# Adding the expert outputs to the rows in memory by accumulating DMAs, instead of storing tiles and gathering them back

## The chip, the cores and the metric

The kernel runs on one core of a Trainium2 chip, in one launch. The metric is the device time of that launch in microseconds. Engines are named as the profile names them: PE (TensorE matmuls; PEld are its weight loads), DVE (VectorE), ACT (ScalarE), POOL (GpSimd) and SP (SyncE, which only issues DMAs). Each engine runs its own instruction list in order, and semaphores tie the lists together.

## The reference, cut to what matters

One layer of a decoder trunk over 1024 prompt rows and 64 sample rows of width 1024 in float32: token mixing, cross attention, and a hierarchical mixture of experts. Only the last one is touched:

```
t = rmsnorm(x, g_ffn)                       # rows x 1024
gates = top-2 experts (of 4) in the best group (of 4), softmax weights
a = silu(t @ w_gate[e]) * (t @ w_up[e]) * gates[..., e]     # 16 experts, 256 hidden
x = x + sum_e a @ w_down[e]
y = rmsnorm(x, g_final)
```

Every row is used by exactly two experts, so there are 2176 (row, expert) pairs. The rows are padded to 9 tiles of 128 (`NT` = 9).

## The kernel before, in words

Three blocks of the program matter. A block ends with all engines meeting.

**Routing** (`routing_block`). For each of the 9 row tiles it computes the normed rows `xs`, stores them to `h_rows` in memory (three buffers; DVE waits for an old store before it overwrites one, L1330), and computes the router's logits. A long chain of small DVE operations then ranks the pairs and gives each one a place in a list of tiles, 128 pairs to a tile, each tile of one expert. Three results matter here: `POS` (for each row the two places of its pairs, L1418 to L1420), `WT` (its two gate weights), and `IDX` (for each tile the 128 rows it takes). `IDX` comes from 18 matmuls of a placement matrix `big` with a matrix `A` of 18 x 32 columns (L1320), and is cast to integers as the block's last operation (L1452). Padding places in a tile point to row 0. While this goes on SP loads the first three experts' weights.

**Experts** (`experts_block`). There are up to 32 tiles; with these inputs 27 are run, for 16 experts: most experts have two tiles, some only one (from 914 to 987 us mostly single ones, so that new weights are needed nearly every step there). An expert's weights are three pieces of 1 MB, loaded by SP, rounded to a high part by ACT (L1552) and a low part by DVE (L1612). Every product is three matmuls of high and low parts. The order is written out by hand, one step per tile. In step s:

- PE: transpose the gathered rows of tile s+1 (`turn`, L1644, 8 transposes), then gate and up of tile s (24 matmuls), then down of tile s-1 (12 matmuls), then transpose a of tile s (`turn_a`, L1666).
- ACT: high part of x of tile s+1, silu of tile s, a piece of weights, high part of a of tile s (after `turn_a`), a second piece, then the two halves of y of tile s-1 out of PSUM (L1582, L1584), a third piece, and then it issues the store of y of tile s-1 to `y_rows` (L1588). A piece is only there when a new expert begins at tile s+2 (the first two) or s+1 (the third).
- DVE: the low parts, and silu(gate) times up (L1628).
- POOL: only the gathers of rows, `h_rows` to `xg` (L1534), one indirect DMA of 128 rows of 4 KB per tile. There are two buffers; the gather of tile j waits until the transposes of tile j-2 are done (L1533) and is needed by the transposes of tile j, the first thing of step j-1.

Call E(j) the end of the transposes of tile j. The gather of tile j+2 is issued at E(j). The copies of y of tile j end shortly after E(j+3), because down of tile j is in step j+1 and step j+2 begins with the transposes of tile j+3.

**Combine** (`combine_block`). After the last y has landed, for each of the 9 row tiles, POOL gathers two tiles from `y_rows` by `POS` (L1728), DVE multiplies each by its weight and adds it to `X` (L1758), ACT squares and sums (L1749), POOL computes the factor in two small operations (L1737, L1740), DVE scales (L1768), and SP stores the result (L1716). Three buffers.

The attention stage before also fills the unused end of `y_rows` from an input (L768) so that no place is undefined.

Of the kernel before, what the change touches and what calls it, by code (L numbers as in the profile page):

```python
# [15 lines left out]
P = 128  # L16
# [647 lines left out]
def attention_stage(nc, io, keep, base, x1_dram, kt_dram, vt_dram, y_dram):  # L664
# [34 lines left out]
    kv_ld, x_ld, fill_st = sem("kv_ld", 4), sem("x_ld", 3), sem("fill_st")  # L699
# [33 lines left out]
    def sp_program(sp):  # L733
# [409 lines left out]
def routing_buffers(nc, top, keep):  # L1143

    def sb(name, shape):
        nonlocal top
        top -= -(-int(np.prod(shape[1:])) * 4 // 64) * 64
        keep[name] = nc.alloc_sbuf_tensor_at("r_" + name, shape, F32, offset=top)
    sb("gffn", [P, D])
    sb("wr", [P, KC, NL2])  # L1150
    sb("brow", [1, NL2])
    sb("before", [P, P])
    sb("cst", [P, NCST])
    sb("tok", [P, 2, NT])
    keep["rc_ld"] = Sems(nc, keep["all"], "r")("c_ld")


def load_routing_buffers(sp, io, keep):
    consts = [(keep["gffn"][:, :], io["g_ffn"].to_broadcast([P, D])), (keep["wr"][:, :, :], io["w_r"]),
              (keep["brow"][:, :], io["b_r"]), (keep["before"][:, :], io["before"]),  # L1160
              (keep["cst"][:, :], io["cst"].to_broadcast([P, NCST])), (keep["tok"][:, :, :], io["tok"])]
# [12 lines left out]
def routing_block(nc, io, keep, h_dram):  # L1174

    with ExitStack() as ctx:
# [3 lines left out]
        POS, WT, IDX, TAB = (keep[n] for n in ("pos", "wt", "idx", "tab"))  # L1180
# [4 lines left out]
        gffn, wr, brow, before, cst, tok, c_ld = (keep[n] for n in ("gffn", "wr", "brow", "before", "cst", "tok", "rc_ld"))  # L1185
# [18 lines left out]
        rk, bk, fl, rr, tt, pf = (sb(n, [P, K2]) for n in ("rk", "bk", "fl", "rr", "tt", "pf"))  # L1204
        cmp8 = sb("cmp8", [P, K2, NTHR - 1])
        A = sb("A", [P, K2, NTILE])
# [20 lines left out]
        def _(sp):  # L1227
            for p in range(3):
                load_piece(sp, io, keep, 0, p)
            for n in range(NT):  # L1230
                sp.wait_ge(xs_ok, n + 1)
                sp.dma_start(h_dram[n * P:(n + 1) * P, :], xs[:, n % XB, :]).then_inc(h_st[n % XB], 16)
                if n in (4, NT - 1):
                    for p in range(3):
                        sp.wait_ge(keep["w_ld"][p], 16 if n == 4 else 32)
                        load_piece(sp, io, keep, 1 if n == 4 else 2, p)
            for b in range(XB):
                sp.wait_ge(h_st[b], 16 * len(range(b, NT, XB)))
# [43 lines left out]
        def _(pe):  # L1282
# [36 lines left out]
            for i in range(K2):  # L1319
                last = pe.matmul(ps[:, 5, 0:NTILE], big[:, i, :], A[:, i, :], start=(i == 0), stop=(i == K2 - 1))  # L1320
# [3 lines left out]
        def _(dve):  # L1324
            dve.wait_ge(c_ld, 16 * keep["routing_loads"])
            for n in range(NT):
                dve.wait_ge(r_ok, 2 * SQ0 + 2 * n + 2)
                if n >= XB:
                    dve.wait_ge(tr_ps, SQ0 + n - XB + 1)
                    dve.wait_ge(h_st[n % XB], 16 * (n // XB))  # L1330
# [76 lines left out]
            for k in range(2):  # L1407
# [8 lines left out]
            dve.scalar_tensor_tensor(out=rr[:, :], in0=fl[:, :], scalar=-float(P), in1=rk[:, :], op0=ALU.mult, op1=ALU.add)  # L1416
            then(v(tt[:, :], bk[:, :], fl[:, :], ALU.add))
# [6 lines left out]
            then(v(A[:, :, :], bcast(tt[:, :], NTILE), itile[:, 0:NTILE].rearrange("p (o n) -> p o n", o=1).to_broadcast(  # L1424
                [P, K2, NTILE]), ALU.is_equal))
            for k in range(2):
                last = v(A[:, k * NT:(k + 1) * NT, :], A[:, k * NT:(k + 1) * NT, :], bcast(tok[:, 0, :], NTILE), ALU.mult)
# [20 lines left out]
            then(v(tef[:, :], end[:, NE - 1:NE].to_broadcast([P, NTAB]), later, ALU.is_gt))  # L1448
            then(r(used[:, 0:2], tef[:, :].rearrange("p (t o) -> p o t", o=2), AX_X, ALU.add))
            then(dve.tensor_scalar(TAB[:, 4, NE:NE + 2], used[:, 0:2], 16.0, None, ALU.mult))  # L1450
            dve.wait_ge(idx_ps, 1)
            dve.tensor_copy(IDX[:, :], ps[:, 5, 0:NTILE])  # L1452
# [12 lines left out]
def experts_block(nc, io, keep, h_dram, y_dram):  # L1465
# [3 lines left out]
    with ExitStack() as ctx:  # L1469
# [5 lines left out]
        ps, ident, IDX, TAB = (keep[n] for n in ("ps", "ident", "idx", "tab"))  # L1475
# [5 lines left out]
        x_ld, y_st = sem("x_ld", 2), sem("y_st", 2)  # L1481
# [26 lines left out]

        def tile_steps(eng, emit):
# [17 lines left out]

        @block.gpsimd
        def _(pool):
# [6 lines left out]
            for j in range(NTILE):  # L1536
                if j <= MIN_TILES:
                    fetch(j)
                else:
                    with pool.If(started(pool, j - 1) >= 1):  # L1540
                        fetch(j)

        @block.scalar
        def _(act):
# [20 lines left out]
            def step(s, like):  # L1565
# [20 lines left out]
                if like >= 1:  # L1586
                    act.wait_ge(y_ok, 2 * s)
# [3 lines left out]
            count = end(act, NE - 1)  # L1591
            stores = [act.value_load(TAB[0:1, 4, NE + par:NE + par + 1], min_val=16, max_val=8 * NTILE) for par in range(2)]
            done = [tail(act, 1 + h) for h in range(2)]
            act.wait_ge(y_st[0], stores[0])
            for h in range(2):
                act.wait_ge(dn_ps, done[h])
                act.copy(y[:, 0, h * 512:(h + 1) * 512], ps[:, 4 + h, :]).then_inc(y_ok, 1)
            act.wait_ge(y_ok, done[1])
            act.dma_start(y_dram[ds((count - 1) * P, P), :], y[:, 0, :]).then_inc(y_st[0], 16)
            act.wait_ge(y_st[0], stores[0] + 16)  # L1600
            act.wait_ge(y_st[1], stores[1])
            act.copy(sg[0:1, 0:1], ident[0:1, 0:1])

        @block.vector
        def _(dve):
# [29 lines left out]
            tile_steps(dve, step)  # L1635

# [54 lines left out]
def combine_block(nc, io, keep, y_dram):  # L1691

    with ExitStack() as ctx:  # L1693
        sem = Sems(nc, keep["all"], "c")
        sb = lambda n, s, d=F32: ctx.enter_context(nc.sbuf_tensor("c_" + n, s, d))
        X, POS, WT, nhalf = (keep[n] for n in ("x", "pos", "wt", "nhalf"))
        NBF = 3
        gf = sb("gf", [P, D])
        o = sb("o", [P, NBF, D])
        yg = sb("yg", [P, NBF, 2, D])  # L1700
        junk = sb("junk", [P, D], BF16)
        st = sb("st", [P, 4 * NT])
        g_ld, y_ld, o_st = sem("g_ld"), sem("y_ld", NBF), sem("o_st", NBF)
        x0_ok, x_ok, o_ok = (sem(n) for n in ("x0_ok", "x_ok", "o_ok"))

        sq_ok, r_ok = (keep["front"][n] for n in ("sq_ok", "r_ok"))
        SQ0 = MC + 3 * NT
        block = ctx.enter_context(nc.Block())

        @block.sync  # L1710
        def _(sp):
            sp.dma_start(gf[:, :], io["g_final"].to_broadcast([P, D])).then_inc(g_ld, 16)
            for t in range(NT):
                sp.wait_ge(o_ok, t + 1)
                if t < TS:
                    sp.dma_start(io["y_p"][t * P:(t + 1) * P, :], o[:, t % NBF, :]).then_inc(o_st[t % NBF], 16)  # L1716
                else:
                    sp.dma_start(io["y_s"], o[0:ROWS_S, t % NBF, :]).then_inc(o_st[t % NBF], 16)
            for b in range(NBF):
                sp.wait_ge(o_st[b], 16 * len(range(b, NT, NBF)))  # L1720

        @block.gpsimd
        def _(pool):
            def fetch(t):
                if t >= NBF:
                    pool.wait_ge(x_ok, t - NBF + 1)
                for k in range(2):
                    pool.indirect_dma_start(yg[:, t % NBF, k, :], None, y_dram[:, :],  # L1728
                                            bass.IndirectOffsetOnAxis(ap=POS[:, k * NT + t:k * NT + t + 1], axis=0)
                                            ).then_inc(y_ld[t % NBF], 16)  # L1730
            fetch(0)
            fetch(1)
            for n in range(NT):
                if n + 2 < NT:
                    fetch(n + 2)
                pool.wait_ge(sq_ok, SQ0 + n + 1)
                pool.tensor_scalar(st[:, 4 * n + 1:4 * n + 2], st[:, 4 * n:4 * n + 1], 1.0 / D, EPS, ALU.mult,  # L1737
                                   ALU.add).then_inc(r_ok, 1)
                pool.wait_ge(r_ok, 2 * SQ0 + 2 * n + 1)
                pool.tensor_tensor(st[:, 4 * n + 2:4 * n + 3], st[:, 4 * n + 1:4 * n + 2], nhalf[:, :],  # L1740
                                   ALU.pow).then_inc(r_ok, 1)

        @block.scalar
        def _(act):
            for t in range(NT):
# [172 lines left out]
```

## Time and profile before

| | us |
|---|---|
| median of 3 runs (lowest to highest) | 1098.05 (1095.61 to 1098.14) |
| the profiled execution's own time | 1098.19 |
| its span in the profile | 1095.2 |
| PE busy | 942.9 (86%) |
| DVE busy | 431.8 (39%) |
| ACT busy | 368.5 (34%) |
| POOL busy | 128.2 (12%) |
| router and placement, to the first gather | about 684 to 753 |
| experts | about 753 to 1036 |
| combine | about 1036 to 1095.2 |

How to read it: "busy" is the time in which an engine runs counted instructions; PE's granted clock is given as a share of full speed (1.00 is 2.4 GHz, 0.50 is 1.2 GHz). The DMA share is the mean busy share of the core's 16 DMA engines. All times in the rows are from the start of the span.

### The profile page before, as it was taken

How to read it: one execution, taken by the hardware profiler on the slowest of the kernel's cores; microseconds unless marked ns; L12 is line 12 of the kernel's file. 1: busy time of each engine (PE TensorE's matmuls, PEld its weight loads, DVE VectorE, ACT ScalarE, POOL GpSimd, SP SyncE). 2: the span in 40 equal slices, each digit the busy share in tenths (PEclk: the TensorE clock that was granted, in tenths of full speed). 3: DMA queues.
4: the chain of work that ended last, by engine and by line, in shares of the span. 5: the costliest groups of instructions: out<-in, count | busy, mean ns of one | idle time of the engine just before them, and what ended most of it. 6: DMA issues, size and time to landing. Idle time of an engine off the chain costs nothing. (4 is left out here: it accounts for less than half of the span.)

```text
span 1095.2 us, 13978 instructions
## 1 busy us (share of the span) xinstructions
PE 942.9 (86%) x4765; PEld 763.4 (70%) x4765; DVE 431.8 (39%) x524; ACT 368.5 (34%) x544; POOL 128.2 (12%) x157
## 2 busy tenths in 40 slices
PE   6996999999999996897999998835999999999600
PEld 5785888888888683456888886624788887778400
DVE  4673121211111242322322222356455658685056
ACT  6762111212021032123211211613556567675212
POOL 0011000000001000000100000401111112211074
PEclk8998999999999998998999999875999999999855
DMA  9881100111107497582000000941487878984186
GB/s 384 324 289 59 48 22 18 39 39 39 39 20 267 166 358 284 213 307 77 1 1 1 29 1 3 342 174 58 174 300 264 292 280 306 349 332 148 64 277 246
DMA packets 37693, 181.64 MB, mean 166 GB/s; under 512 B 4299, under 2 KB 8779, under 8 KB 26970
## 3 DMA queue, kind: packets, MB, share of 16 engines
q1 hardware_dynamic: 26866, 141.83, 35.0%
q0 software_dynamic: 6864, 24.68, 7.2%
q10 hardware_dynamic: 3888, 14.16, 3.2%
q8 instruction: 44, 0.72, 0.3%
q14 instruction: 31, 0.25, 0.1%
HBM read 147.85 MB, written 40.78 MB: 172 GB/s over the span
## 5 line engine op out<-in xcount | busy, mean ns | idle before, releaser
L1612 DVE TENSOR_TENSOR Wl<-raw,Wh x48 | 109.9, 2292 | 73.2 <-ACT Wh L1552 73.2
L1552 ACT CAST Wh<-raw x48 | 91.6, 1911 | 55.3 <-issue 53.6
L1459 PE MATMUL ps<-Wh,e_xTh 128*128 x216 | 87.2, 404 | 4.0 <-issue 3.4
L550 PE MATMUL ps<-f_win_h,f_hTh 128*128 128x512 f32 x216 | 85.9, 398 | 0.6 <-DVE f_hTl L442 0.6
L1461 PE MATMUL ps<-Wh,e_xTl 128*128 x216 | 84.7, 392 | 0.0
L1460 PE MATMUL ps<-Wl,e_xTh 128*128 x216 | 84.6, 392 | 0.0
L552 PE MATMUL ps<-f_win_l,f_hTh 128*128 128x512 f32 x216 | 84.3, 390 | 0.0
L551 PE MATMUL ps<-f_win_h,f_hTl 128*128 128x512 f32 x216 | 84.1, 389 | 0.0
L1534 POOL DMA_INDIRECT e_xg<-h_rows,idx x28 | 46.2, 1652 | 247.7 <-PE ps L1644 199.3
L1459 PE MATMUL ps<-t_WKh,t_hTh 128*128 128x512 f32 x128 | 51.7, 404 | 6.2 <-ACT t_E L810 6.2
L1459 PE MATMUL ps<-f_rg_h,f_cTh 128*128 128x512 f32 x144 | 56.7, 394 | 0.0
L1461 PE MATMUL ps<-f_rg_h,f_cTl 128*128 128x512 f32 x144 | 56.2, 390 | 0.0
L1460 PE MATMUL ps<-f_rg_l,f_cTh 128*128 128x512 f32 x144 | 56.2, 390 | 0.0
L1459 PE MATMUL ps<-t_VWh,t_pTh 128*128 128x512 f32 x128 | 50.4, 394 | 2.4 <-DVE t_pTl L960 2.4
L1461 PE MATMUL ps<-t_WKh,t_hTl 128*128 128x512 f32 x128 | 50.8, 397 | 0.0
L1460 PE MATMUL ps<-t_WKl,t_hTh 128*128 128x512 f32 x128 | 50.8, 397 | 0.0
L1459 PEld LDWEIGHTS ps<-Wh,e_xTh 128*128 128x128 f32 x216 | 40.8, 189 | 14.0 <-issue 6.2
L1460 PE MATMUL ps<-t_VWl,t_pTh 128*128 128x512 f32 x128 | 49.8, 389 | 0.0
L1461 PE MATMUL ps<-t_VWh,t_pTl 128*128 128x512 f32 x128 | 49.8, 389 | 0.0
L1459 PE MATMUL ps<-Wh,e_aTh 128*128 (+1 forms) x108 | 43.1, 399 | 5.3 <-issue 5.3
L550 PEld LDWEIGHTS ps<-f_win_h,f_hTh 128*128 128x128 f32 x216 | 40.6, 188 | 8.8 <-DVE f_hTl L442 0.9
L1461 PEld LDWEIGHTS ps<-Wh,e_xTl 128*128 128x128 f32 x216 | 40.7, 188 | 8.7
(302 smaller groups left out, 1812.7 us busy)
## 6 DMA issues: line engine op xcount, KB each, us to landing
raw<-in_w_e SPq DMA_DIRECT2D x48, 1024.0 KB, 6.7
y_rows<-e_y ACTq DMA_DIRECT2D x27, 512.0 KB, 5.6
t_ring<-in_kc SPq DMA_DIRECT2D x8, 1024.0 KB, 17.5
t_ring<-in_vc SPq DMA_DIRECT2D x8, 1024.0 KB, 8.6
f_win_raw<-in_w_in SPq DMA_DIRECT2D x3, 2048.0 KB, 22.6
f_xin<-in_x SPq DMA_DIRECT2D x9, 512.0 KB, 3.6
x_rows<-f_xin SPq DMA_DIRECT2D x9, 512.0 KB, 2.6
y_rows<-in_x SPq DMA_DIRECT2D x1, 4608.0 KB, 17.2
```

Of the source, the lines that this page charges most:

```text
L550: pe.matmul(ps[:, bank, :], hTh[:, c, :], win_h[i][:, c, :], start=(c == 0), stop=False)
L551: pe.matmul(ps[:, bank, :], hTl[:, c, :], win_h[i][:, c, :], start=False, stop=False)
L552: last = pe.matmul(ps[:, bank, :], hTh[:, c, :], win_l[i][:, c, :], start=False, stop=(c == KC - 1))
L1459: pe.matmul(out, xh, wh, start=(n == 0), stop=False)
L1460: pe.matmul(out, xh, wl, start=False, stop=False)
L1461: last = pe.matmul(out, xl, wh, start=False, stop=(n == len(pairs) - 1))
L1534: pool.indirect_dma_start(xg[:, j % 2, :], None, h_dram[:, :], bass.IndirectOffsetOnAxis(ap=IDX[:, j:j + 1], axis=0)).then_inc(x_ld[j % 2] ...
L1552: act.copy(Wh[q][:, ds(off, PIECE)], raw[q][:, ds(off, PIECE)]).then_inc(hi_ok[q], 1)
L1612: dve.tensor_tensor(Wl[q][:, ds(off, PIECE)], raw[q][:, ds(off, PIECE)], Wh[q][:, ds(off, PIECE)].bitcast(F32), ALU.subtract).then_inc(lo_ ...
```

## The change: what it does

- `y_rows` is gone. A table `acc_rows` in memory first receives the rows of x after attention: ten stores of 512 KB that SP issues at the end of routing (nine row tiles, and one more of scratch rows for padding).
- Routing computes, besides `IDX`, a gate weight for each place of each tile (`GATE`): `A` gets twice the columns (18 x 64). Row numbers are kept plus one, so that a padding place is seen as 0 and sent to a scratch row of its own. `POS` is gone. `idx_last` is the index column of the last tile. Some six small DVE operations stand behind the matmuls instead of one. One more `h_rows` store of 512 KB gives the scratch rows defined data.
- In the experts, DVE multiplies by the gate weight in the operation that multiplies silu(gate) by up. ACT no longer issues stores of y. POOL issues, per tile, an indirect DMA with `compute_op=add` that adds y of tile s-1 to the rows in `acc_rows`. It waits for y and for the previous add to have landed. In POOL's list it stands behind the gather of tile s+2, and ahead of the gather of tile s+3.
- The last tile's y is written into `X`'s last tile as a buffer, added the same way, and then SP loads all nine tiles of `acc_rows` back into `X`, ACT squares and sums each, POOL computes the factors in four groups (tile 0; 1 and 2; 3 to 5; 6 to 8), DVE scales in place and SP stores. The combine block and its meeting of engines are gone.
- The fill of `y_rows` in the attention stage (4.6 MB) and its wait on SP are gone.

```
 attention, SP:
-        for lo in range(MIN_TILES, NTILE, NT):
-            n = min(NT, NTILE - lo) * P
-            sp.dma_start(y_dram[lo * P:lo * P + n, :], io["x"][0:n, :]).then_inc(fill_st, 16)
-        sp.wait_ge(fill_st, 16 * -(-(NTILE - MIN_TILES) // NT))
 routing, SP:
+                if n == 0:
+                    sp.dma_start(h_dram[NT * P:NT * P + P, :], xs[:, n % XB, :]).then_inc(h_st[n % XB], 16)
...
+            for n in range(NT + 1):
+                sp.dma_start(acc_dram[n * P:(n + 1) * P, :], X[:, n % NT, :]).then_inc(keep["acc_st"], 16)
 routing, DVE (xs waits for both stores of buffer 0):
-                    dve.wait_ge(h_st[n % XB], 16 * (n // XB))
+                    dve.wait_ge(h_st[n % XB], 16 * (n // XB + (n % XB == 0)))
 routing, DVE and PE:
-            then(dve.scalar_tensor_tensor(out=pf[:, :], in0=tt[:, :], scalar=float(P), in1=rr[:, :], op0=ALU.mult,
-                                          op1=ALU.add))
-            then(dve.tensor_copy(POS[:, :], pf[:, :]))
...
             for k in range(2):
-                last = v(A[:, k * NT:(k + 1) * NT, :], A[:, k * NT:(k + 1) * NT, :], bcast(tok[:, 0, :], NTILE), ALU.mult)
+                own = slice(k * NT, (k + 1) * NT)
+                then(v(A[:, own, 0, :], A[:, own, 1, :], bcast(tok[:, 0, :], NTILE), ALU.mult))
+                last = v(A[:, own, 1, :], A[:, own, 1, :], bcast(WTr[:, k, :], NTILE), ALU.mult)
...
-                last = pe.matmul(ps[:, 5, 0:NTILE], big[:, i, :], A[:, i, :], start=(i == 0), stop=(i == K2 - 1))
+                last = pe.matmul(ps[:, 5, 0:2 * NTILE], big[:, i, :], A[:, i, :, :].rearrange("p a n -> p (a n)"),
+                                 start=(i == 0), stop=(i == K2 - 1))
...
-            dve.tensor_copy(IDX[:, :], ps[:, 5, 0:NTILE])
+            dve.tensor_copy(GATE[:, :], ps[:, 5, NTILE:2 * NTILE])
+            then(dve.tensor_scalar(none[:, :], ps[:, 5, 0:NTILE], 0.0, pad[:, :], ALU.is_equal, ALU.mult))
+            then(dve.scalar_tensor_tensor(out=none[:, :], in0=none[:, :], scalar=-1.0, in1=ps[:, 5, 0:NTILE], op0=ALU.add,
+                                          op1=ALU.add))
+            then(dve.tensor_copy(IDX[:, :], none[:, :]))
+            then(v(none[:, :], none[:, :], last_tile[:, :], ALU.mult))
+            then(r(used[:, 0:1], none[:, :], AX_X, ALU.add))
+            dve.tensor_copy(keep["idx_last"][:, :], used[:, 0:1])
 experts, POOL:
+            def add(j):
+                pool.wait_ge(y_ok, 2 * j + 2)
+                pool.wait_ge(*((y_st, 16 * j) if j else (acc_st, 16 * (NT + 1))))
+                pool.indirect_dma_start(acc_dram[:, :], bass.IndirectOffsetOnAxis(ap=IDX[:, j:j + 1], axis=0), y[:, j % 2, :],
+                                        None, compute_op=ALU.add).then_inc(y_st, 16)
+            fetch(0)
+            fetch(1)
+            with ExitStack() as maybe:
+                for s in range(NTILE):
+                    if s >= MIN_TILES:
+                        maybe.enter_context(pool.If(started(pool, s) >= 1))
+                    if s + 1 < MIN_TILES:
+                        fetch(s + 2)
+                    elif s + 2 < NTILE:
+                        with pool.If(started(pool, s + 1) >= 1):
+                            fetch(s + 2)
+                    if s >= 1:
+                        add(s - 1)
+            every, but_one = tail(pool, 2), sums(pool, 1)
+            pool.wait_ge(y_st, but_one)
+            pool.tensor_tensor(mark[:, 0:1], nhalf[:, :], nhalf[:, :], ALU.add)
+            pool.wait_ge(y_ok, every)
+            pool.tensor_tensor(mark[:, 1:2], nhalf[:, :], nhalf[:, :], ALU.add).then_inc(mark_ok, 1)
+            pool.wait_ge(mark_ok, 1)
+            pool.indirect_dma_start(acc_dram[:, :], bass.IndirectOffsetOnAxis(ap=keep["idx_last"][:, 0:1], axis=0), y_last,
+                                    None, compute_op=ALU.add).then_inc(y_st, 16)
 experts, ACT:
-                        act.wait_ge(y_st[par], 8 * (s - 1 - par))
+                        act.wait_ge(y_st, 16 * (s - 2))
...
-                    act.dma_start(y_dram[ds((s - 1) * P, P), :], y[:, par, :]).then_inc(y_st[par], 16)
 experts, DVE:
-                dve.tensor_tensor(sg[:, :], sg[:, :], ps[:, 2 + like % 2, FE:2 * FE], ALU.mult).then_inc(a_ok, 1)
+                dve.scalar_tensor_tensor(out=sg[:, :], in0=sg[:, :], scalar=GATE[:, ds(s, 1)],
+                                         in1=ps[:, 2 + like % 2, FE:2 * FE], op0=ALU.mult, op1=ALU.mult).then_inc(a_ok, 1)
 experts, SP, at the end:
+            sp.wait_ge(gu_ps, end(sp, NE - RING))
+            sp.dma_start(gf[:, :], io["g_final"].to_broadcast([P, D])).then_inc(g_ld, 16)
+            sp.wait_ge(y_st, sums(sp, 0))
+            for t in range(NT):
+                sp.dma_start(X[:, t, :], acc_dram[t * P:(t + 1) * P, :]).then_inc(r_ld[t][0], 16)
+            for t in range(NT):
+                sp.wait_ge(o_ok, t + 1)
+                if t < TS:
+                    sp.dma_start(io["y_p"][t * P:(t + 1) * P, :], X[:, t, :]).then_inc(o_st[t % 3], 16)
+                else:
+                    sp.dma_start(io["y_s"], X[0:ROWS_S, t, :]).then_inc(o_st[t % 3], 16)
```

## Rows read from the trace of the kernel before

**Rows 1.** Windows: stretch and length; PE, PEld, DVE, ACT, POOL busy; clock; DMA share; GB/s.
```profile
739.00:753.00 14.00, 7.89 (x36) 7.76 (x36) 10.05 (x29) 0.00 (x0) 0.00 (x0) 0.50 0.00 1
...
783.00:914.00 131.00, 131.00 (x648) 109.76 (x647) 75.29 (x63) 79.49 (x93) 24.19 (x15) 1.00 0.82 282
914.00:987.00 73.00, 67.12 (x320) 53.71 (x318) 53.53 (x40) 51.07 (x54) 12.55 (x8) 1.00 0.91 334
...
1029.00:1036.00 7.00, 5.46 (x12) 3.81 (x12) 0.00 (x0) 1.17 (x2) 0.00 (x0) 0.53 0.01 4
1036.00:1095.20 59.20, 0.00 (x0) 0.00 (x0) 33.90 (x27) 10.53 (x19) 33.09 (x36) 0.53 0.74 253
```

**Rows 2.** Timeline, POOL, 846 to 860: start, length, engine, line, what; idle before.
```profile
848.39 2.43 POOL L1534 DMA_INDIRECT e_xg<-h_rows,idx  x1 [8.36 <-PE ps L1644]
857.69 0.94 POOL L1534 DMA_INDIRECT e_xg<-h_rows,idx  x1 [6.87 <-PE ps L1644]
```

**Rows 3.** Timeline, ACT, 844 to 860: the second piece and the last halves of y.
```profile
848.88 1.91 ACT L1552 CAST Wh<-raw  x1 [1.05 <-issue]
...
851.17 0.59 ACT L1584 COPY e_y<-ps 128x512 f32<-128x512 f32 x1
...
857.84 0.59 ACT L1584 COPY e_y<-ps 128x512 f32<-128x512 f32 x1
```

**Rows 4.** Line L1534 (gathers) in 753-783, 783-914, 914-987: durations ns; issue to landing.
```profile
L1534 POOL DMA_INDIRECT e_xg<-h_rows,idx x5: 936/1123/1837, 753.5 to 773.2; - x5
DMA to landing us min/median/max: 4.3/4.6/5.2
...
L1534 POOL DMA_INDIRECT e_xg<-h_rows,idx x15: 936/2417/2717, 783.2 to 913.6; - x15
DMA to landing us min/median/max: 6.3/7.2/8.4
...
L1534 POOL DMA_INDIRECT e_xg<-h_rows,idx x8: 936/1712/2472, 913.6 to 986.8; - x8
DMA to landing us min/median/max: 6.3/9.3/11.8
```

**Rows 5.** Line L1170 (weight pieces, 1 MB each) in 846 to 856, the same columns.
```profile
L1170 SPq DMA_DIRECT2D raw<-in_w_e x3: 328/328/328, 847.1 to 854.6; - x3
...
DMA to landing us min/median/max: 4.8/6.1/8.4
```

**Rows 6.** Timeline, all engines: PE after its last pause, the last y.
```profile
1029.55 0.77 PE L1459 MATMUL ps<-Wh,e_aTh 128*128 128x512 f32 x1 [5.26 <-issue]
...
1035.05 0.59 ACT L1597 COPY e_y<-ps 128x512 f32<-128x512 f32 x1 [1.92 <-PE ps L1461]
```

**Rows 7.** Line L1728 (combine's first six gathers), then the timeline of the last tile.
```profile
L1728 POOL DMA_INDIRECT c_yg<-y_rows,pos x6: 933/937/937, 1039.6 to 1045.8; - x6
...
DMA to landing us min/median/max: 5.3/6.2/6.4
...
1088.40 1.06 ACT L1749 ACTIVATE c_junk<-x 128x1024 bf16<-128x1024 f32 x1 [5.59 <-DVE x L1758]
...
1089.64 0.19 POOL L1737 TENSOR_SCALAR c_st<-c_st 128x1 f32<-128x1 f32 x1 [5.33 <-ACT c_junk L1749]
...
1090.49 1.29 DVE L1768 SCALAR_TENSOR_TENSOR c_o<-x,c_st,c_gf 128x1024 f32<-128x1024 f32 x1 [0.93 <-POOL c_st L1740]
```

**Rows 8.** Timeline 716 to 760 (placement's end), and a wait of 684 to 753.
```profile
743.41 0.83 DVE L1427 TENSOR_TENSOR r_A<-r_A,r_tok 128x288 f32<-128x288 f32 x2
...
744.29 7.89 PE L1320 MATMUL ps<-r_A,r_big 128*128 128x32 f32 x36 [13.07 <-DVE r_A L1427]
...
752.29 0.19 DVE L1452 CAST idx<-ps 128x32 int32<-128x32 f32 x1 [2.81 <-PE ps L1320]
...
DVE r_xs L1331 <- DMA h_rows<-r_xs: 15.7, 2, 10.2
```

**Rows 9.** The page's DMA issues: what, engine, count, KB each, us to landing.
```profile
f_xin<-in_x SPq DMA_DIRECT2D x9, 512.0 KB, 3.6
```

More of the change, by code:

```diff
@@ L1154, in routing_buffers @@
     sb("tok", [P, 2, NT])
+    sb("pad", [P, 1])
     keep["rc_ld"] = Sems(nc, keep["all"], "r")("c_ld")
@@ L1179, in routing_block @@
         X, ps, ident, nhalf = keep["x"], keep["ps"], keep["ident"], keep["nhalf"]
-        POS, WT, IDX, TAB = (keep[n] for n in ("pos", "wt", "idx", "tab"))
+        WT, IDX, TAB, GATE = (keep[n] for n in ("wt", "idx", "tab", "gate"))
         K2 = 2 * NT
@@ L1184, in routing_block @@
         BT = lambda n: slice(6, 8) if n % 2 else slice(0, 2)
-        gffn, wr, brow, before, cst, tok, c_ld = (keep[n] for n in ("gffn", "wr", "brow", "before", "cst", "tok", "rc_ld"))
+        gffn, wr, brow, before, cst, tok, pad, c_ld = (keep[n] for n in ("gffn", "wr", "brow", "before", "cst", "tok", "pad",
+                                                                          "rc_ld"))
         ones = sb("ones", [P, P])
@@ L1473, in at @@
             return nc.alloc_sbuf_tensor_at("e_" + n, s, d, offset=keep["base"] + int(kb * KB))
-        ps, ident, IDX, TAB = (keep[n] for n in ("ps", "ident", "idx", "tab"))
+        ps, ident, IDX, TAB, GATE, X, st = (keep[n] for n in ("ps", "ident", "idx", "tab", "gate", "x", "ast"))
         Wh, Wl, raw, w_ld = keep["Wh"], keep["Wl"], keep["raw"], keep["w_ld"]
@@ L1480, in experts_block @@
         sg = at("sg", [P, FE], 178)
-        x_ld, y_st = sem("x_ld", 2), sem("y_st", 2)
+        nhalf = keep["nhalf"]
+        y_last, junk, gf = X[:, TS, :], at("junk", [P, D], 144, BF16), at("gf", [P, D], 8)
+        mark = at("mark", [P, 2], 148)
+        x_ld, y_st, acc_st = sem("x_ld", 2), sem("y_st"), keep["acc_st"]
+        r_ld = [(q, 16 * NE) for q in w_ld] + keep["attention_ld"]
+        (g_ld, G0), (o_st, O0) = (keep["front"]["c_ld"], 16), (keep["front"]["x1_st"], 16 * NT // 3)
+        mark_ok, o_ok = sem("mark_ok"), sem("o_ok")
+        sq_ok, r_ok = (keep["front"][n] for n in ("sq_ok", "r_ok"))
+        SQ0 = MC + 3 * NT
+        FACTORS = (0, 1, 3, 6)
         hi_ok, lo_ok = sem("hi_ok", 3), sem("lo_ok", 3)
@@ new lines, in _ @@
+            stat = st[:, :].rearrange("p (t f) -> p f t", f=4)
+            for g, t in enumerate(FACTORS):
+                upto = (FACTORS + (NT,))[g + 1]
+                pool.wait_ge(sq_ok, SQ0 + upto)
+                pool.tensor_scalar(stat[:, 1, t:upto], stat[:, 0, t:upto], 1.0 / D, EPS, ALU.mult, ALU.add).then_inc(r_ok, 1)
+                pool.wait_ge(r_ok, 2 * SQ0 + 2 * g + 1)
+                pool.tensor_tensor(stat[:, 2, t:upto], stat[:, 1, t:upto], nhalf[:, :].to_broadcast([P, upto - t]),
+                                   ALU.pow).then_inc(r_ok, 1)
@@ L1635, in _ @@
             tile_steps(dve, step)
+            dve.wait_ge(g_ld, G0 + 16)
+            for t in range(NT):
+                if t in FACTORS:
+                    dve.wait_ge(r_ok, 2 * SQ0 + 2 * FACTORS.index(t) + 2)
+                dve.scalar_tensor_tensor(out=X[:, t, :], in0=X[:, t, :], scalar=st[:, 4 * t + 2:4 * t + 3],
+                                         in1=gf[:, :], op0=ALU.mult, op1=ALU.mult).then_inc(o_ok, 1)
         @block.tensor
@@ L1688, in _ @@
             down(NTILE - 1, NE, (NE - 1) % RING * PIECE, end(pe, NE - 1), [tail(pe, 0)] * 2)
[L1691 to L1745, printed above, removed]
-                act.wait_ge(x_ok, t + 1)
-                if t:
-                    act.wait_ge(sq_ok, SQ0 + t)
-                act.activation(junk[:, :], X[:, t, :], ACT.Square, accum_out=st[:, 4 * t:4 * t + 1]).then_inc(sq_ok, 1)
-        @block.vector
-        def _(dve):
-            def add(t):
-                for k in range(2):
-                    dve.wait_ge(y_ld[t % NBF], 32 * (t // NBF + 1))
-                    if k:
-                        dve.wait_ge(x0_ok, t + 1)
-                    dve.scalar_tensor_tensor(out=X[:, t, :], in0=yg[:, t % NBF, k, :], scalar=WT[:, k, t:t + 1],
-                                             in1=X[:, t, :], op0=ALU.mult, op1=ALU.add).then_inc(x_ok if k else x0_ok, 1)
-            add(0)
-            dve.wait_ge(g_ld, 16)
-            for t in range(NT):
-                if t + 1 < NT:
-                    add(t + 1)
-                dve.wait_ge(r_ok, 2 * SQ0 + 2 * t + 2)
-                if t >= NBF:
-                    dve.wait_ge(o_st[t % NBF], 16 * (t // NBF))
-                dve.scalar_tensor_tensor(out=o[:, t % NBF, :], in0=X[:, t, :], scalar=st[:, 4 * t + 2:4 * t + 3],
-                                         in1=gf[:, :], op0=ALU.mult, op1=ALU.mult).then_inc(o_ok, 1)
```

74 lines of the change are left out of this document (37 added, 37 removed).

## The prediction

> **What bounds the kernel now.** I read the windows by stage first. In the experts' double-tile stretch PE is busy for all of 131 us at full clock, and in the single-tile stretch for 67 of 73 us [rows 1]. So a step there costs what PE needs, unless something PE waits for comes later. The timeline of POOL gives the length of a step: the gather's starts 848.39 and 857.69 are the ends of the transposes of tiles 10 and 11, 9.30 us apart [rows 2]. In the combine PE does nothing for 59.2 us and the DMA engines run at 0.74 [rows 1]: this is a chain of gather, add, square, factor, scale, at the end of everything. So the change takes work out of a stage in which PE is idle and hangs it into the stage in which PE has no slack. The question is whether the gathers there stay early enough.
>
> **Part 1, the tail (gain).** Let Z = 1035.64, the end of the last copy of y [rows 6]. Before, the span ends at Z + 59.6. After:
>
> - POOL's mark and its semaphore, 0.5, then the last add. No row shows an accumulating DMA. Nearest rows: gathers of the same bytes, 4.3 when quiet, 6.4 in the combine's queue, up to 11.8 [rows 4, 7]. I take 6.4, as it also has to read what it adds to: Z + 6.9.
> - SP issues nine loads of 512 KB, 4.72 MB. Full rate is 334/0.91 = 367 GB/s [rows 1], so 12.9 us of transfer; one load takes 3.6 us, of which 1.4 is transfer [rows 9]. The last lands at Z + 6.9 + 2.2 + 12.9 = Z + 22. The squares (1.24 each, 1088.40 to 1089.64 [rows 7]) keep up with loads that come every 1.43 us.
> - Last group: square 1.24, factor 0.85 (1089.64 to 1090.49), three scalings of 1.28: Z + 28. The last store and the end of the program took 3.4 us behind the last scaling (1091.78 to 1095.2): Z + 31.5.
> - But the stores stand behind the loads in one queue: 4.72 MB in and 4.45 MB out at 367 GB/s are 25 us from Z + 8, and with 2.2 for the last landing Z + 35. I take this later one. Gain: 59.6 - 35 = **24.6 us** (bounds 18, if the add takes 11.8, and 30, if it takes 4.3 and the queue doesn't bind).
>
> **Part 2, routing (loss).** `pf` and `POS` go: 0.4 us. Two more multiplications of A of 0.42 each [rows 8], with the waits between them: +0.9. The 36 passes of 219 ns [rows 8] get 64 columns instead of 32; the weight loads alone fill 7.76 of their 7.89 us [rows 1], so nothing if these bind, and +7.9 if every pass doubled; I take +0.5, near the end that the loads speak for. Behind the matmuls six more small operations of 0.19 and a semaphore, 0.22 each [rows 8]: +1.3. The extra `h_rows` store lies on a path: DVE already waited 15.7 us for two of these stores [rows 8], and now waits for both stores of buffer 0: 0.52 MB at 367 GB/s is +1.4. Together 0.9 - 0.4 + 0.5 + 1.3 + 1.4 = **+3.7 us** (2 to 11). The ten stores to `acc_rows` fall in a stretch without transfers (placement, share 0.00 [rows 1]) and are only waited for by the first add, so nothing. The fill that goes had nobody waiting for it: nothing. The wider DVE multiplication by the gate: the same 256 elements, and PE has its down matmuls between: nothing.
>
> **Part 3, the gathers in the experts (loss, and the step that decides).** Before, the gather of tile j+2 starts at E(j), so it has 9.3 + 8.26 = 17.6 us until the transposes that need it. After, POOL's list is gather s+2, add s-1, gather s+3. So the gather of tile j+4 is queued behind the add of tile j, which waits for y of tile j; y is complete only after E(j+3), and the transposes of tile j+4 are due at E(j+3) + 9.30 - 1.04 = E(j+3) + 8.26. All of add issue, gather issue and landing must fit in there.
>
> With rows: E(10) = 848.39, the transposes of tile 11 are due at 856.65. y of tile 7 is complete at 851.76, because ACT has a piece of weights (1.91) before it [rows 3]. The add's issue 851.83 to 852.8 (0.94, the short form of rows 2), 0.3 between two issues, gather from 853.1. In this stretch gathers land in 6.3 to 8.4, median 7.2; quiet ones in 4.3 to 5.2 [rows 4]. The new place coincides with two of the three weight pieces (issued up to 854.6 [rows 5]); the gather at 857.69, which also meets these two, landed in 7.6. I take 7.5. Ahead of the gather in POOL's queue lies the add. Bounds: nothing (they overlap), and a whole landing of 6.4. The six combine gathers, issued each 1.24 us, landed in 5.3 to 6.4 [rows 7], so one transfer holds its follower up little; an add moves its bytes twice, two such pitches, one of which passes during the gather's own issue: I take 1.2. Landing at 861.8, **5.1 us late**.
>
> In the other parity y is complete at 858.43, 0.74 after E(11) (no piece before it [rows 3]); the gather lands some 10 us later at 868.4, when the transposes would be due at 861.8 + 9.3 = 871.1: no stall. And y of tile 9 isn't earlier for any of this, since it hangs on PE's step. So the cost is 5.1 us per two steps.
>
> - Turns 4 to 17 (double-tile stretch): 7 pairs x 5.1 = 36.
> - Turns 18 to 24: E from 913.6 to 986.8, 20.9 us a pair, each with pieces before y, landings with a mean of 9.1 (8 gathers, median 9.3 [rows 4]). A pair now takes 9.3 + 4.4 (transposes of a to y) + 1.3 + 9.1 + 1.2 = 25.3: +4.4 x 3.5 = 15.
> - The last three: no pieces left, +2.
> - PE's clock: after the one pause of 5.26 us in the experts it ran at the lower level, 1.2 GHz, for the 12 matmuls that followed (0.53 granted over the window, 5.46 us for them [rows 1, 6], where the 24 + 12 matmuls and 10 transposes of a whole step take 9.3). Pauses of 5.1 are of that size; 0 to 2.5 us per pair, I take 1: +7.
>
> Sum **+60 us** (bounds of this mechanism 30 and 92: gather 6.3 with nothing for the add and no clock; gather 8.4, 2.5 for the add, 2.5 for the clock). The add doesn't gate itself: it has 6.9 us or more until the next y, about its own landing. ACT loses an issue of 0.34 per step, but that isn't late today.
>
> The Trainium skill ("DMA: Bandwidth & Descriptors", section "Issuing engines are not separate DMA queues") says that DMAs of all issuers run on the same 16 engines and interleave. The trace agrees: landings rise from 4.6 to 7.2 and 9.3 as the share rises [rows 1, 4]. It speaks against this change, as does "Collectives: The Full Stack" (section "The bandwidth ceiling"), by which an adding transfer needs two source reads and is slower for that; no run here shows it yet. By it the add would occupy its queue twice as long as a gather; by the first page's fit of 2 us plus bytes at 436 GB/s a gather would land in 3.2, an estimate below any row here.
>
> **Sum.** 60 + 3.7 - 24.6 = +39 on the profiled execution's 1098.19: 1137. The median of the runs, 1098.05, gives the same.
>
> **Rivals.**
>
> - *The gather is as quick as the quiet ones* (4.7, add rides free). Then it is 1.2 late, 7 x 1.2 = 8, nothing in the single stretch: 8 + 3.7 - 24.6 = -13: **1085**, faster. For: the 6.3 ones had an issue of 2.4 us, so 3.9 behind it. Against: no gather in 783 to 987 landed under 6.3, and the share of 0.82 to 0.91 rises by 0.5 MB read per tile. Break-even is a landing near 5.8 with the add's hold included. Chance 0.15.
> - *The add holds the queue:* the gather's data starts only when the add has landed. 851.83 + 6.4 + 3.7 + 2.6 (loaded against quiet) = 864.5, 7.9 late: 55, + 26 in the single stretch, + 3, and longer pauses bring the clock down each time, 10.5 pairs x 2.5 = 26: +110 + 3.7 - 24.6: **1187**. For: an accumulating transfer is on no row and must read and write memory. Against: six queued gathers overlapped well [rows 7]. Chance 0.20.
> - *The tail gives little* (last add 12, stores and loads slow one another): 10 less gain: **1147**. Chance 0.05; inside the range.
>
> **How the numbers follow.** Forecast 0.60 with its own range 1107 to 1169. With the rivals the range is 1090 to 1185. No change means within 0.3%, about 3 us, what a measurement of this kernel can tell. Faster: nearly all of the first rival and nothing else, 0.14. Same 0.02, slower 0.84.
>
> **What would show it.** PE idle before the transposes (`turn`) with a DMA into `e_xg` as releaser, about 5 us at every second tile; the experts' stage 55 to 65 us longer; POOL's gathers each starting 1.2 us behind an add; clock under 1.00 in parts of 783 to 987. The tail from the last y to the end about 35 us. Wrong if gathers behind adds land under 6 us, or if steps stay 9.3 us.

## The result and the profile after

| | before | changed |
|---|---|---|
| median, us | 1098.1 (1095.6 to 1098.6, 4 runs) | 1180.8 (1177.6 to 1186.6, 4 runs) |
| ratio | 1 | 1.076 [1.072, 1.081] |
| profiled span, us | 1095.2 | 1184.9 |

The change costs 83 us where 39 were forecast. By stage, from the start of the first gather and the end of the last copy of y, in the profiled executions (the changed kernel's was the slowest of its four, 1186.6 us, so the stages add up to 90):

| stage | before | changed | forecast | measured |
|---|---|---|---|---|
| to the first gather | 753.5 | 757.4 | +3.7 | +4.0 |
| experts (first gather to last y) | 282.2 | 393.7 | +60 | **+111.5** |
| last y to the end | 59.6 | 33.8 | -24.6 | -25.8 |

The windows of the changed kernel (columns as in [rows 1]) show an expert stage in which neither PE nor the DMA engines are full, at a clock of 0.85 where it was 1.00, and a tail of 34 us:

```profile
788.00:965.00 177.00, 124.70 (x550) 102.68 (x548) 67.74 (x55) 68.75 (x80) 39.02 (x26) 0.85 0.62 184
965.00:1110.00 145.00, 109.73 (x472) 89.41 (x471) 71.40 (x53) 70.00 (x74) 34.83 (x20) 0.86 0.69 214
...
1151.00:1184.90 33.90, 0.00 (x0) 0.00 (x0) 11.12 (x9) 10.48 (x19) 5.51 (x10) 0.54 0.81 286
```

The waits from 787 to 1110 (engine and line, what it waited for, us, times, longest) name the releaser: PE's transposes wait for the gather, POOL waits for y and for the add before.

```profile
POOL acc_rows L1587 <- ACT e_y L1663: 192.0, 15, 18.9
PE ps L1723 <- DMA e_xg<-h_rows,idx: 84.3, 12, 8.9
POOL acc_rows L1587 <- DMA acc_rows<-e_y,idx: 49.1, 6, 8.8
```

One pair of tiles, from POOL's timeline (it answers to [rows 2]):

```profile
830.72 2.66 POOL L1587 DMA_INDIRECT acc_rows<-e_y,idx  x1 [18.91 <-ACT e_y L1663]
833.69 0.98 POOL L1580 DMA_INDIRECT e_xg<-h_rows,idx  x1 [0.30 <-issue]
843.31 1.58 POOL L1587 DMA_INDIRECT acc_rows<-e_y,idx  x1 [8.64 <-DMA acc_rows<-e_y,idx]
845.20 0.98 POOL L1580 DMA_INDIRECT e_xg<-h_rows,idx  x1 [0.30 <-issue]
```

From the timeline of all engines in the same pair: the last half of y, the DVE subtraction that runs beside the add's issue, and PE before and behind its pause.

```profile
829.63 2.29 DVE L1684 TENSOR_TENSOR Wl<-raw,Wh  x1 [0.32 <-ACT Wh L1631]
829.87 0.58 ACT L1663 COPY e_y<-ps 128x512 f32<-128x512 f32 x1
...
835.15 0.38 PE L1745 MATMUL ps<-ident,e_sg 128*128 128x128 f32 x2
...
844.19 1.97 PE L1723 MATMUL ps<-ident,e_xg 128*128 128x128 f32 x8 [8.66 <-DMA e_xg<-h_rows,idx]
...
856.21 1.04 PE L1723 MATMUL ps<-ident,e_xg 128*128 128x128 f32 x8
```

and the landings of that add and that gather (the lines of L1587 and L1580 in windows of 2 us):

```profile
L1587 POOL DMA_INDIRECT acc_rows<-e_y,idx x1: 2662/2662/2662, 830.7 to 830.7; - x1
DMA to landing us min/median/max: 11.8/11.8/11.8
...
L1580 POOL DMA_INDIRECT e_xg<-h_rows,idx x1: 980/980/980, 833.7 to 833.7; - x1
DMA to landing us min/median/max: 10.5/10.5/10.5
```

What moved meanwhile, from the DMA view of three windows, 833 to 836.5, 836.5 to 841.9 and 842 to 844.2: queue, packets, MB, share of the 16 engines' time. q1 is the queue of SP's transfers (here the weights), q0 that of POOL's; an add and a gather move 0.52 MB each.

```profile
q1 hardware_dynamic: 104, 0.85, 84.9%
...
q1 hardware_dynamic: 158, 1.16, 54.0%
q0 software_dynamic: 139, 0.53, 48.8%
...
q0 software_dynamic: 143, 0.52, 57.3%
```

Read it in order. y is complete at 830.45; the add is issued in 2.66 us; the gather behind it starts at 833.69 and lands at 844.2, 8.66 us after PE wanted it. In POOL's queue nothing moves up to 836.5, while the first weight piece does; then the add's half MB moves beside the second piece, up to about 841.9; the gather's half MB moves only behind it. So the gather is issued 3.0 us behind the add's start, but its data waits for the add's. It landed 1.6 us after the add here; in all the traces with adds, POOL's DMAs of this stage landed in the order of their issue, and a gather issued while an add was in flight never landed less than 1.0 us after it. The step behind the pause lasts from 844.19 to 856.21, 12.0 us instead of 9.3. The next gather (845.20) is in time. The pattern repeats: pauses of 7.8, 8.7, 8.7, 8.7, 8.9, 8.5, 8.8, 8.0, 8.6 and 6.3 us at the transposes of tiles 5, 7, ..., 23, together 83 us of the 111.5; the ten steps behind them are 20 us longer in all than the same steps before.

### The profile page after: what moved, and what is told of

It is laid out like the page before. It is cut to its first block and busy times, and to the rows that moved or that the text cites. A ratio compares the mean times of both kernels' runs of the same rounds, so it can differ in the third digit from the quotient of the medians.

```text
span 1184.9 us, 13989 instructions
## 1 busy us (share of the span) xinstructions
PE 970.2 (82%) x4765; PEld 784.3 (66%) x4765; DVE 413.5 (35%) x514; ACT 367.9 (31%) x543; POOL 141.5 (12%) x158
## 5 line engine op out<-in xcount | busy, mean ns | idle before, releaser
L1684 DVE TENSOR_TENSOR Wl<-raw,Wh x48 | 109.9, 2292 | 80.6 <-ACT Wh L1631 80.6
L1723 PE MATMUL ps<-ident,e_xg 128*128 128x128 f32 x224 | 41.0, 344 | 96.5 <-DMA e_xg<-h_rows,idx 94.0
L1723 PEld LDWEIGHTS ps<-ident,e_xg 128*128 128x128 f32 x224 | 33.7, 178 | 100.1 <-DMA e_xg<-h_rows,idx 97.3
L1474 PE MATMUL ps<-Wh,e_xTh 128*128 x216 | 95.7, 443 | 1.7 <-issue 1.7
L1475 PE MATMUL ps<-Wl,e_xTh 128*128 x216 | 91.1, 422 | 0.0
L1476 PE MATMUL ps<-Wh,e_xTl 128*128 x216 | 90.6, 419 | 0.0
L1587 POOL DMA_INDIRECT acc_rows<-e_y,idx x26 | 56.7, 2183 | 283.0 <-ACT e_y L1663 216.0
L1474 PEld LDWEIGHTS ps<-Wh,e_xTh 128*128 128x128 f32 x216 | 45.6, 211 | 13.3 <-issue 3.3
L1476 PEld LDWEIGHTS ps<-Wh,e_xTl 128*128 128x128 f32 x216 | 44.7, 207 | 10.6
L1475 PEld LDWEIGHTS ps<-Wl,e_xTh 128*128 128x128 f32 x216 | 45.6, 211 | 9.1
## 6 DMA issues: line engine op xcount, KB each, us to landing
h_rows<-r_xs SPq DMA_DIRECT2D x10, 512.0 KB, 10.5
```

Of the source, the lines that this page charges most:

```text
L1474: pe.matmul(out, xh, wh, start=(n == 0), stop=False)
L1475: pe.matmul(out, xh, wl, start=False, stop=False)
L1476: last = pe.matmul(out, xl, wh, start=False, stop=(n == len(pairs) - 1))
L1587: pool.indirect_dma_start(acc_dram[:, :], bass.IndirectOffsetOnAxis(ap=IDX[:, j:j + 1], axis=0), y[:, j % 2, :], None, compute_op=ALU.add) ...
L1684: dve.tensor_tensor(Wl[q][:, ds(off, PIECE)], raw[q][:, ds(off, PIECE)], Wh[q][:, ds(off, PIECE)].bitcast(F32), ALU.subtract).then_inc(lo_ ...
L1723: last = pe.transpose(ps[:, c // 4, c % 4 * P:(c % 4 + 1) * P], xg[:, like % 2, c * P:(c + 1) * P], ident[:, :])
```

## The experiments

Each kernel was run beside the kernel before on the same chip. Times are medians; the ratio is to the kernel before, which ran at 1097.3 us beside experiments 1 to 4, at 1093.9 beside 5 to 8 and at 1096.7 beside 9, so differences between experiments of different groups are good to some 4 us. Stages are those of one profiled execution each.

**1. The gather ahead of the add.**

```
-            fetch(0)
-            fetch(1)
+            for j in range(4):
+                fetch(j)
...
-                    if s + 1 < MIN_TILES:
-                        fetch(s + 2)
+                    if s + 3 < MIN_TILES:
+                        fetch(s + 4)
...
                     if s >= 1:
                         add(s - 1)
```

> POOL's list is changed so that the gather of tile s+4 stands ahead of the add of tile s-1 (the changed kernel: gather s+2, add s-1, gather s+3). Nothing else moves, all adds stay. Theory 'queue position' (the gather is late because it stands behind the wait for y and the add): PE's waits for gathers (91 us in the changed kernel) fall under 10, the experts' stage comes back to about 285 to 295 us (394 in the changed kernel, 282 before), and the time is 1075 to 1090. Rival 'bandwidth' (the adds' reading and writing fills the DMA engines, wherever they stand): PE still waits 50 us or more, 1130 to 1175.

Measured: **1078.4 us**, 0.981 [0.978, 0.985]: faster than both kernels, with an expert stage of 289.7 us, as the theory had it. Its POOL timeline and its window of the double-tile stretch:

```profile
852.38 2.89 POOL L1587 DMA_INDIRECT acc_rows<-e_y,idx  x1 [8.50 <-DMA acc_rows<-e_y,idx]
855.57 2.05 POOL L1580 DMA_INDIRECT e_xg<-h_rows,idx  x1 [0.30 <-issue]
860.72 1.59 POOL L1587 DMA_INDIRECT acc_rows<-e_y,idx  x1 [3.09 <-DMA acc_rows<-e_y,idx]
```

```profile
787.00:918.00 131.00, 130.96 (x647) 109.58 (x646) 75.38 (x63) 78.58 (x93) 49.31 (x28) 1.00 0.92 274
```

PE is busy for all of 131 us again, at full clock, with the same adds in the same stage. Gathers here take no less time than before (5.6 to 11.3 from 787 to 991, median 8.5); they have 17 us for it again instead of 8. The place in POOL's list carries 102 us. Refuted is the rival that the adds' traffic fills the DMA engines wherever they stand: the DMA share is higher (0.92) in the fast kernel than in the slow one (0.62). That is a mean over a stage: inside the changed kernel's pauses the engines are full (the windows above), and experiment 6 prices that.

**2. No adds, the wait kept.**

```
-                pool.indirect_dma_start(acc_dram[:, :], ..., y[:, j % 2, :], None, compute_op=ALU.add).then_inc(y_st, 16)
+                pool.tensor_tensor(marks[:, j:j + 1], nhalf[:, :], nhalf[:, :], ALU.add).then_inc(n_st, 16)
```

> The changed kernel with the 26 adds of the expert stage left out: POOL still waits for y, then does one tiny operation in place of the accumulating DMA; only the last tile's add is done, so the sum of the experts is left out. It separates the wait from the add. Theory 'the add carries most of it' (its issue of 2.7 us and the time it holds the queue): the gather starts at y + 0.4 us and lands in about 7.5, 3 us late per pair of tiles instead of 8.7: experts' stage 310 to 325 us, 1100 to 1115. Rival 'the wait and the collision with the weights carry it' (the gather meets two or three weight pieces and needs 10.4 us whoever is ahead): 6 us late per pair, stage 345 to 370, 1135 to 1160.

Measured: **1137.0 us**, 1.035. Pauses of mostly 4.4 to 5.2 us remain, one per pair (47 us in 11), and the step behind a pause still takes about 11.8. So the wait alone, with the weight pieces it runs into, costs 59 us over the first experiment, and the adds the other 44. The rival's number came, but not its mechanism: the gather landed in 8.4 (the one issued at 847.0), not 10.4. The stand-in operation's 1.39 us and 0.9 more of landing than the theory's 7.5 make the pause 5 us instead of 3, and the slow step comes on top.

**3. Plain stores in place of adds.**

```
-                                        None, compute_op=ALU.add).then_inc(y_st, 16)
+                                        None).then_inc(y_st, 16)
```

> The changed kernel with the adds of the expert stage as plain indirect stores to the same rows (no read of the destination, no addition; the sum of the experts is left out). Theory 'adding is what is expensive' (second read): landings of these DMAs fall from 11.8 and 6.2 to about 8.5 and 5, gathers behind them from 10.4 to about 8, 1135 to 1155. Rival 'any 512 KB at this place costs the same': 1170 to 1182.

Measured: **1162.5 us**, 1.059: between both forecasts. A store instead of an add gives 18 us of the 44; the other 26 are there with a plain store of the same 512 KB. Its lines, and the changed kernel's of the same stretch, 783 to 1000:

```profile
L1587 POOL DMA_INDIRECT acc_rows<-e_y,idx x16: 978/2044/2055, 786.4 to 994.3; - x16
DMA to landing us min/median/max: 3.9/6.4/8.8
```

```profile
L1587 POOL DMA_INDIRECT acc_rows<-e_y,idx x15: 1581/1947/2677, 788.7 to 992.9; - x15
DMA to landing us min/median/max: 5.9/7.1/12.0
```

The quickest differ by 2.0 us (3.9 and 5.9), of which 0.6 is POOL's issue (0.98 and 1.58). The maxima stand at different places; at the same place, the six with a pause behind them from 820 to 985, the stores landed in 6.3 to 7.2 us and the adds in 11.8 to 12.0, and the gathers behind them in 9.0 to 10.0 and 10.3 to 10.7.

**4. The kernel before with late gathers.**

```
+                if j >= 4:
+                    pool.wait_ge(y_ok, 2 * (j - 4) + 2)
```

> The kernel before, with the one addition that the gather of tile j also waits until y of tile j-4 is complete, as it does in the changed kernel; stores of y stay plain and on ACT's queue. No gain in the tail. Theory 'the add carries most of it': gather at y + 0.1, landing 7.5, 2.7 us late per pair: 1125 to 1135. Rival 'wait and weights carry it': gathers land in about 10, 5.5 us late and a slower clock behind: 1160 to 1180.

Measured: **1140.6 us**, 1.039, +43. Neither forecast: the gathers that PE waited for landed mostly in 5.3 to 7.5 us, two in 9.1 and 9.9, and the steps behind were slow all the same. The wait alone slows the kernel before too. PE's pauses are only 25.6 us in 11; another 14 are in the steps behind them: behind a pause of 2.16 us the step from 847.25 to 860.52 took 13.3 us.

**5. Wait, then gather, then add.**

```
+                    pool.wait_ge(y_ok, 2 * s)
                     fetch(s + 3)
                     add(s - 1)
```

> The changed kernel with one exchange: the gather of tile j+4 still waits for y of tile j, but stands ahead of the add of tile j instead of behind it. All adds stay. It separates the wait from standing behind the add. In the changed kernel PE pauses 8.7 us per pair of tiles, with adds left out 5.0 (of which 1.4 is the stand-in operation). Theory 'wait and add each carry about half': pause 3 to 5 us per pair, each with 2.5 us of slow clock behind it, 1120 to 1140. Rival 'the adds load the DMA engines wherever they stand': pause over 6 us, 1155 to 1175.

Measured: **1128.1 us**, 1.031, within the theory's range; pauses 34 us in 12, of 0.4 to 6.6. The exchange of two neighbours in POOL's list is worth 53 us; the wait, with all adds present, is worth the other 50 down to the first experiment.

**6. Small weight pieces.**

```
-                    load_piece(sp, io, keep, n, p)
+                    at = n % RING * FC * D
+                    sp.dma_start(keep["raw"][p][:, at:at + 64], io["w_e"][n * P:(n + 1) * P, p * FC * D:p * FC * D + 64]
+                                 ).then_inc(w_ld[p], 16)
```

> The changed kernel, but from the fourth expert on a weight piece is a DMA of 32 KB instead of 1 MB; ACT and DVE round two tiles of x in place of the weights (same shapes and times), so the experts' weights are left out. Theory 'collision with the weight pieces makes the add 11.8 us and the gather behind it 10.4 us long': they fall to about 6.2 and 6, the pause per pair from 8.7 to about 4.5, the slow clock behind it stays: 1120 to 1145. Rival 'the add is long by itself where DVE runs beside it': landings stay over 9, 1165 to 1180.

Measured: **1130.3 us**, 1.033, within the theory's range. All landings shrink; add and gather from 783 to 1000:

```profile
L1589 POOL DMA_INDIRECT acc_rows<-e_y,idx x18: 1580/2650/2676, 781.6 to 993.3; - x18
DMA to landing us min/median/max: 5.9/7.0/7.5
...
L1582 POOL DMA_INDIRECT e_xg<-h_rows,idx x18: 980/990/3021, 783.6 to 996.3; - x18
DMA to landing us min/median/max: 5.4/6.0/6.6
```

Pauses are 42 us in 13, most of about 4. So of the 8.7 some 4.5 are the collision with the two weight pieces that SP issues about 2 us after y is complete (832.6 and 833.6 in the changed kernel). Without a collision an add takes 5.9 to 7.5 and a gather behind it 6.0, where one with nothing ahead took 4.2 to 4.9 (experiment 2, every second one). POOL's issue of 2.65 stays: the collision isn't what makes it long.

**7 and 9. PE kept busy through the pause**, with 60 and with 84 transposes.

```
+                if like in range(5, 24, 2):
+                    for _ in range(60):
+                        pe.transpose(ps[:, 7, 0:P], ident[:, :], ident[:, :])
                 pe.wait_ge(x_ld[like % 2], 8 * (j - like % 2) + 16)
```

> The changed kernel, with 60 extra transposes of the identity into an unused PSUM bank (about 7.8 us at full clock) on PE ahead of the transposes of tiles 5, 7, ..., 23, the ones that wait 8.7 us for their gather. It keeps PE busy through most of the pause. Theory 'each pause also costs 2.7 us of slow clock afterwards' (the step behind a pause takes 12.0 us, the other 9.4): these steps fall to about 9.5, ten times 2.5: 1150 to 1160. Rival 'the step behind the pause is long for another reason': 1178 to 1190.

> As the run with 60 extra transposes ahead of the transposes of tiles 5, 7, ..., 23, but with 84. The 60 took 6.7 us and left a pause of 2.7 us, and in its trace the clock still went to 0.50 behind it for about 3 us, so it gained 6 us only. 84 take 9.4 us and leave no pause (they end up to 0.7 us after the gather's landing). Theory 'the slow clock behind the pause costs 2.5 us per pair': the step behind it takes 9.3 to 9.6 instead of 12.0, the granted clock is 1.00 in the stage, ten pairs: 1155 to 1165. Rival 'the clock goes down for another reason than the pause': steps stay at 11.5 to 12, 1175 to 1190.

Measured: **1174.6** and **1173.4 us**, ratios 1.074 [1.066, 1.081] and 1.070 [1.062, 1.078], both short of the forecast. These intervals overlap the changed kernel's [1.072, 1.081], so that the time fell at all is not shown; what is shown are the steps and the clock. With 60, a pause of 2.7 us was left and the clock fell behind it. With 84:

```profile
863.34 9.33 PE L1721 MATMUL ps<-ident 128*128 128x128 f32 x84
873.46 1.09 PE L1726 MATMUL ps<-ident,e_xg 128*128 128x128 f32 x8 [0.78 <-DMA e_xg<-h_rows,idx]
876.42 0.49 PE L1474 MATMUL ps<-Wh,e_xTh 128*128 x1 [1.87 <-issue]
```

Nine of the ten steps behind took 9.3 to 10.2 us, 9.9 on the mean, instead of 11.9 in the changed kernel (one, above, with pauses of 0.8 and 1.9, took 13.1), and the clock of the stage was 0.99. So the slow step is the clock's, by some 2 us per pair; part of the rest is that PE, once through the transposes, stands for another 0.3 to 0.6 us, once 1.9, before the next matmul ("issue"; in the lines above, 876.42 with 1.87). Two things in the trace eat what the steps gain: the 84 take 0.7 more than the old pause, and the gathers behind adds landed in 10.9 instead of 10.5 on the mean, so that PE still waited 0.8 and 0.4 us for two of them. What the clock costs alone is therefore about 2 us per pair, from the steps; no run gave it back whole.

**8. The first experiment without adds.** The same list as in 1 with the edit of 2.

> The kernel with the gather of tile s+4 ahead of the add of tile s-1 (1078.4), with the 26 adds of the expert stage left out (the sum of the experts is left out, a tiny operation stands in). It prices what the adds still cost once they stand off PE's path. Its stage is 290 us against 282.5 before the change. Theory 'what is left of the difference is DMA load': 1068 to 1073. Rival 'they are hidden, the rest is elsewhere': 1076 to 1079.

Measured: **1074.3 us**, 0.982 of its neighbours (they ran at 1093.9, so against the first experiment's 0.981 it is no different). That lies between both forecasts. What the adds cost once off the path can't be told from none by the times; the expert stages of the two profiled executions, 289.7 with adds and 283.5 without, hint at some 6 us, one execution each and on different chips.

## Why the prediction was wrong

*Tail: right.* 33.8 us against 35. The last add landed in 6.0 (6.4 taken), the loads took 3.4 to 11.7, and the last scaling ended 28.7 after the last y (28 written) and 5.0 before the end (3.4 written). So the end lies between the two paths of the forecast, 31.5 and 35.

*Routing: right,* +4.0 against +3.7. The matmuls with 64 columns took 7.94 against 7.89, so the +0.5 was nothing; six operations behind them took 1.2, up to 756.41; DVE's waits for stores rose from 15.7 to 16.8. The closeness of the sum is partly luck: the same routing code in the other kernels began its first gather between 751.9 and 757.4.

*The gathers: the right wait, place and rhythm, and a size too small by almost half.* One pause per pair at the transposes of every second tile, the add ahead, PE in time at the other. The pause was 8.66 where 5.1 was written. What failed is the sum for the landing: it let the gather run 7.5 us from its own issue and added 1.2 for the add ahead, where the gather's data had to wait until the add's had moved, and the add itself took 11.8 beside two weight pieces. Term by term:

- "The add's issue 851.83 to 852.8 (0.94, the short form)". It took 2.66 us: +1.7. The 2.4 form stood in [rows 2] and was half of all gathers in [rows 4]. In the trace after, the adds at 830.72, 860.88, 891.26 and 920.20, which start while DVE's subtraction L1684 runs, take 2.66 to 2.68; those at 843.31, 873.47 and 904.21, with DVE idle, take 1.58 to 1.59. In each pair of the double-tile stretch from 820 on y is complete while the second piece's subtraction runs, so the long form was not a matter of chance here.
- "I take 7.5 ... I take 1.2", 8.7 for the gather behind the add. It was 10.4 to 10.7: +1.8. Without weights it is 6.0 (experiment 6), without adds 8.4 (2), with both 10.5. I had priced each against one other transfer; here an add, a gather and two weight pieces meet, and POOL's queue takes them in order. The 1.2 came from the six combine gathers [rows 7], a stretch without weights, and for such a stretch it is about right (6.0 behind an add, 4.2 to 4.9 without); beside weights the gather's landing was the add's plus 1.6.
- "0 to 2.5 us per pair, I take 1" for the clock. The steps behind pauses were 1.2 to 3.0 us longer than before up to tile 17 and 0.6 to 2.3 behind it, 2.7 in the pair shown. Even pauses of 2.2 us brought the clock down in part of the cases (experiment 4).

How long POOL is held can be read off. An add's issue that starts inside such a subtraction ends 1.46 to 1.48 us after it, whatever was left of it: with 0.49 us left the issue took 1.95 (992.94), with 0.81 left 2.27 (1054.49), with 1.20 left 2.66 (830.72), with 1.67 left 3.13 (1021.49). In the kernel before the gathers' issues did the same, 0.81 to 0.82 after. So the long form could be priced from there: the gather issued at 848.39 [rows 2] took 2.43 and began while this ran:

```profile
847.72 2.29 DVE L1612 TENSOR_TENSOR Wl<-raw,Wh  x1 [1.80 <-ACT Wh L1552]
```

The Trainium skill ("DMA: Bandwidth & Descriptors", section "SWDGE vs HWDGE vs iDMA") says that POOL writes the descriptors into state in SBUF out of which DVE locks it during its 2-port perf mode. The trace agrees in that POOL was held until DVE was through; whether this subtraction runs in that mode no run shows, and no run took the subtraction away.

In the pair shown the forecast has 6.1 and the trace 11.4 (8.7 and 2.7). Over the ten pairs the pauses of 83 us and the 20 us of longer steps make 103 of the stage's 111.5; the rest is in smaller pauses (0.6, 0.8 and 2.8 us) and in other steps. The single-tile stretch, forecast at +4.4 per pair, wasn't spared: the same pauses ran on to tile 23, and from the transposes of tile 17 to those of tile 23 a pair took 9.4 us more than before.

Three smaller readings were off. "The add doesn't gate itself": in the pair shown the next y was complete at 837.7, and its add was issued only at 843.31, behind the landing of the add before (six idle stretches of POOL ended so, 49.1 us in all, in the waits above). It cost PE nothing, since the gather behind it had time. "Wrong if gathers behind adds land under 6 us": in this other parity they did (5.5 at 845.20, 5.8 at 875.36), where nothing waits for them. And E(j) was read from the gather's start; the transposes of tile 10 ended at 848.13, 0.26 before, so by the same rows the gather is 0.3 us later than written.

*The rival "the add holds the queue"* (0.20, 1187) came nearest, and in the pair shown it had the mechanism: the gather's data moved when the add's had moved, and they landed at 842.5 and 844.2. That its number came so close is partly luck: it had 6.4 for the add and 6.3 for the gather behind it, where the trace has 11.8 and 1.6. Experiment 5 shows that standing behind the add costs 53 us; experiments 2 and 3 show that more than half of what the adds cost in this place is there with a plain store too. *The rival "as quick as the quiet ones"* fell: no gather behind an add landed under 5.5. *Bandwidth* as a load that counts wherever the adds stand is refuted by experiment 1; as a collision in the pause it is real (experiment 6).

The rule of the Trainium skill ("Collectives: The Full Stack", section "The bandwidth ceiling"), that adding needs two source reads and is slower for that, has the right sign here: adds landed 2 us later than plain stores at the quickest and about 5 later beside weights. By share times length of the windows above, the add's half MB kept the 16 engines for 2.6 us and the gather's for 1.3.

## What to carry to other kernels

A transfer queued behind a wait is as late as what the wait is for, plus everything that stands between, the whole landing of the transfer ahead included; count from the event that the wait is for to the deadline, and reorder the queue's list before judging the idea. Here the idea was sound and one position in POOL's list hid it: 1180.8 against 1078.4, and 1098.1 before. Price a transfer at the moment where it will run, with all that will be in flight there, and add the slow clock to the pauses of PE: here it followed even one of 2.2 us.

## What was not expected of the hardware

- An accumulating indirect DMA of 128 rows of 4 KB landed 5.9 to 6.4 us after the start of its issue when little else was in flight, the quickest plain one 3.9, and POOL took 1.58 us instead of 0.98 to issue it.
- POOL's issue of an indirect DMA that started inside one of DVE's weight subtractions ended 0.81 to 0.85 us (gathers) or 1.46 to 1.48 us (adds) after the subtraction's end.
- POOL's transfers moved in the order of their issue: in the pair shown the gather's half MB only behind the add's.
- PE's clock was at 0.50 behind pauses of 2.2 and 2.7 us, not only behind the 5.3 of [rows 6]. A window of the kernel with late gathers (experiment 4), behind its pause of 2.2 us and one of 0.9 after the eight transposes, columns as in [rows 1]:

```profile
849.30:854.80 5.50, 5.50 (x13) 4.34 (x14) 3.40 (x2) 0.74 (x1) 0.00 (x0) 0.50 0.67 265
```

and one of the kernel with 60 transposes (experiment 7), behind the 2.75 that were left and one of 0.8:

```profile
870.00:872.00 2.00, 1.96 (x5) 1.58 (x6) 1.23 (x1) 0.27 (x1) 0.00 (x0) 0.50 1.02 197
```

- After a wait for a gather, where the eight transposes ran at full clock (1.1 us), PE stood for another 0.3 to 0.9 us, once 1.9, before its first matmul of the next group; where they ran at half clock (1.97 us) it did not.
